# A hybrid decoder trunk on eight cores: sample taps in four parts, two additions to x moved, 31 taps in equal column blocks, constants on another queue

## What was changed

Five edits: the 31 taps in three nearly equal column blocks, with their eviction in two instructions; the sample taps of the last piece in four parts, two of them behind the B product; one addition to x ahead of the second convolution of the last feed-forward piece and one behind it; the constants issued by ScalarE, with the first tile of x loaded in halves; and one small activation ahead of the final rows.

```diff
     def tap_room(i):
-        if i == 4:
-            return mixF[:, 5 * W:6 * W], ((0, 8), (8, 16), (16, 24), (24, 31))
-        return mixF[:, 4 * W:6 * W] if i < 4 else mixF[:, 6 * W:8 * W], ((0, 16), (16, 31))
+        if i < 4:
+            return mixF[:, 4 * W:6 * W], ((0, 16), (16, 31))
+        first = 5 * W if i == 4 else 13 * W // 2
+        return mixF[:, first:first + W], ((0, 8), (8, 16), (16, 24), (24, 31))
...
     def _(sp):
-        sp.dma_start(out=identF[:], in_=ident_d).then_inc(*ident_in.hit("ident"))
-        sp.dma_start(out=cst[:], in_=cst_d).then_inc(*cst_in.hit("cst"))
-        sp.dma_start(out=vecs[:, 0:NVM], in_=vecs_d[0, :, 0:NVM]).then_inc(*mvec_in.hit(0))
         for ti, (src, r0, n, _c, _x) in enumerate(tiles):
...
+            if ti == 0:
+                for h in range(2):
+                    sp.dma_start(out=xin[0][:, h * 1024:h * 1024 + 1024], in_=src[r0:r0 + n, h * 1024:h * 1024 + 1024]).then_inc(*x_first[h].hit("x"))
+                continue
...
     def conv31(l, i):
-            blocks = cols(NP - LO)
+            blocks = [(0, 0, 348), (512, 348, 348), (1024, 696, NK - 696)]
             for q in range(8):
-                for c0, n in blocks:
+                for p0, c0, n in blocks:
                     for j in range(4):
                         u = u0 + 4 * q + c0
-                        ins = pe.matmul(ps[32 * j:32 * j + 32, c0:c0 + n], lhsT=tapm[:, 4 * q + j, :], rhs=slot(12 + j)[:, u:u + n],
+                        ins = pe.matmul(ps[32 * j:32 * j + 32, p0:p0 + n], lhsT=tapm[:, 4 * q + j, :], rhs=slot(12 + j)[:, u:u + n],
...
         for ti, (_s, _r, n, _c, _x) in enumerate(tiles):
-            pe.wait_ge(*x_in[ti % NXI].at(ti))
+            if ti > 0:
+                pe.wait_ge(*x_in[ti % NXI].at(ti))
             for half in range(2):
+                if ti == 0:
+                    pe.wait_ge(*x_first[half].at("x"))
...
     def conv_out(l, i):
-            act.activation(out=ccf(i)[:, c:NP - KEEP], in_=tile_of[("K", l, i)][:, 0:NP - LO], func=AF.Identity, bias=V("cb", i)).then_inc(*act_done.hit("K", l, i))
+            ps = tile_of[("K", l, i)]
+            act.activation(out=ccf(i)[:, 0:696].rearrange("p (b c) -> p b c", b=2), in_=ps[:, 0:1024].rearrange("p (b c) -> p b c", b=2)[:, :, 0:348],
+                           func=AF.Identity, bias=V("cb", i)).then_inc(*act_done.hit())
+            act.activation(out=ccf(i)[:, 696:NK], in_=ps[:, 1024:1024 + NK - 696], func=AF.Identity, bias=V("cb", i)).then_inc(*act_done.hit("K", l, i))
...
+        act.dma_start(out=identF[:], in_=ident_d).then_inc(*ident_in.hit("ident"))
+        act.dma_start(out=vecs[:, 0:NVM], in_=vecs_d[0, :, 0:NVM]).then_inc(*mvec_in[0].hit("v"))
+        act.dma_start(out=cst[:], in_=cst_d).then_inc(*cst_in.hit("cst"))
         act.wait_ge(*dve_done.at("eps"))
...
+        act.activation(out=ystat[:, 15:16], in_=epsT[:], func=AF.Ln).then_inc(*act_done.hit())
         for ti, (_c, n, _d, _r) in enumerate(rows_y):
...
                 v.tensor_tensor(out=by3(slot(kslot[4 + i])), in0=spread(tile_of[("B", l, i)], W), in1=by3(tb0[:, 0:W]), op=MUL).then_inc(*dve_done.hit("ev", "B", l, i))
+                if i == 0:
+                    taps(5, 2)
+                    taps(5, 3)
...
+                    if f == NF - 1 and side == 1:
+                        x_add(None, ("D", l, NG - 2, 0), 0)
                     conv3((tb0, tb1)[side], "f", l, (f, side), Eb, FS_OFF, "fw", uc)
                 if f == NF - 1:
-                    x_add(None, ("D", l, NG - 2, 0), 0)
+                    x_add(None, ("D", l, NG - 2, 1), 1)
...
-                            for dc in range(1 if g == NG - 2 else 0, 16):
+                            for dc in range(2 if g == NG - 2 else 0, 16):
```

More of the change, by code:

```diff
@@ L235, in _emit @@
     ident_in = sig("ident_landed", 16)
-    mvec_in = sig("mixer_vectors_landed", 16)
+    mvec_in = [sig(f"mixer_vectors_landed{k}", 16) for k in range(DEPTH)]
     fvec_in = sig("ffn_vectors_landed", 16)
@@ L239, in _emit @@
     x_in = [sig(f"x_landed{k}", 16) for k in range(4)]
+    x_first = [sig(f"x_first_half{k}_landed", 16) for k in range(2)]
     w_in = [sig(f"weights_landed{k}", 16) for k in range(NHALF)]
@@ L445, in _ @@
                 sp.wait_ge(*act_done.at("Q", l, 0))
-                sp.dma_start(out=vecs[:, 0:NVM], in_=vecs_d[l + 1, :, 0:NVM]).then_inc(*mvec_in.hit(l + 1))
+                sp.dma_start(out=vecs[:, 0:NVM], in_=vecs_d[l + 1, :, 0:NVM]).then_inc(*mvec_in[l + 1].hit("v"))
             for sg in range(11):
@@ L844, in _ @@
         for l in range(DEPTH):
-            act.wait_ge(*mvec_in.at(l))
+            act.wait_ge(*mvec_in[l].at("v"))
             for i in range(6):
@@ L912, in _ @@
             if l < LAST:
-                act.wait_ge(*mvec_in.at(l + 1))
+                act.wait_ge(*mvec_in[l + 1].at("v"))
                 for dc in range(16):
                     x_done(2 * l + 2, dc, "n1g", LO)
+        act.activation(out=ystat[:, 15:16], in_=epsT[:], func=AF.Ln).then_inc(*act_done.hit())
         for ti, (_c, n, _d, _r) in enumerate(rows_y):
@@ L964, in _ @@
         v.memset(epsT[:], EPS).then_inc(*dve_done.hit("eps"))
-        v.wait_ge(*mvec_in.at(0))
+        v.wait_ge(*mvec_in[0].at("v"))
         for ti, (_s, _r, n, col0, xd) in enumerate(tiles):
```

## The program it belongs to

```python
def hybrid_layer(x, states, weights):
    proj = rmsnorm(x, norm1_g) @ w_in                 # 2048 -> 4352, split into the parts below
    y_pool = ((mean_over(2, 4, 8, 16)(u_pool) - u_pool) @ pool_w) * pool_scale
    y_sconv = gate_b * causal_dwconv3(gate_c * h_b)   # 6 pieces of 128 channels
    v = glu_a * sigmoid(glu_g)                        # 6 pieces of 128 channels
    c_c = causal_dwconv31(v)                          # y[t] = sum over 31 taps of w[i] * ext[t + i]
    y_cconv = silu(rmsnorm(c_c + cconv_b, cconv_norm_g))
    x = x + concat(y_pool, y_sconv, y_cconv) @ w_out
    up = causal_dwconv3(rmsnorm(x, norm2_g) @ w_up)   # 2048 -> 2 * 5632
    return x + (silu(up[..., :5632]) * up[..., 5632:]) @ w_down
# two layers, then y = rmsnorm(x, final_norm_g); the last rows of every ext are outputs too
```

## The kernel as it stood

| | kernel before |
|---|---|
| time, median of 3 | 3261.53 us (3082.35 to 3344.79) |
| the profiled execution's own time | 3082.5 us |
| its span, slowest core | 3081.0 us (all cores 3077.6 to 3081.0) |
| mean granted TensorE clock, each core | 0.997 |
| busy PE / PEld | 3044.1 us (99%) / 1782.6 us (58%) |
| busy DVE / ACT / POOL | 1760.6 / 666.6 / 463.0 us |
| chain that ended last | PE 95%, DVE 2%, ACT 1%, issue 1% |
| matmuls of line 538 (input and up projections) | 1968.8 us busy |
| matmuls of line 706 / 683 (down and output products) | 674.4 / 255.9 us busy |
| matmuls of line 584 (31 taps) | 46.4 us busy, 1152 matmuls |
| transposes of line 621 (x at the start) | 26.1 us busy |

### Profiler output for the unedited kernel

The page is one execution under the profiler, slowest core; times in us unless marked ns, Lnnn a source line. Parts: engine busy times, 40 slices in busy tenths (PEclk is TensorE's granted clock), DMA queues, the critical chain, the costliest instruction groups (busy, mean ns, idle before and its releaser), DMA issues.

```text
span 3081.0 us, 48275 instructions; the slowest of 8 cores (3077.6 to 3081.0 us)
## 1 busy us (share of the span) xinstructions
PE 3044.1 (99%) x19254; PEld 1782.6 (58%) x19274; DVE 1760.6 (57%) x2125; ACT 666.6 (22%) x817; POOL 463.0 (15%) x430
## 2 busy tenths in 40 slices
PE   7999999999999999999999999999999999999998
PEld 6555555555555555555555555555555555555555
DVE  4876435762664476267678653376446626744753
ACT  4212123220221122022242212232112202201213
POOL 1111111111111111111211111111111111111120
PEclk9999999999999999999999999999999999999999
DMA  9876777767876876876897667777687677768783
GB/s 185 129 89 68 73 69 63 73 63 70 75 73 58 79 67 64 74 69 64 86 120 112 63 69 69 67 71 69 63 73 70 64 71 72 72 61 78 68 109 128
DMA packets 824882, 243.17 MB, mean 79 GB/s; under 512 B 803260, under 2 KB 815412, under 8 KB 822068
## 3 DMA queue, kind: packets, MB, share of 16 engines
q0 software_dynamic: 745632, 191.13, 67.8%
q1 hardware_dynamic: 70136, 40.60, 5.6%
q10 hardware_dynamic: 8892, 8.35, 1.2%
HBM read 403.56 MB, written 17.02 MB: 137 GB/s over the span
## 4 chain that ended last, share of the span: by engine, by line
PE 95%; DVE 2%; ACT 1%; issue 1%; DMA 0%; SPq 0%; DVEq 0%; ACTq 0%
PE ps L538 62%; PE ps L706 22%; PE ps L683 8%; PE ps L584 1%; PE ps L728 1%; DVE sb_mix L1000 0%; DVE sb_mix L1003 0%; DVE sb_mix L1007 0%; PE ps L621 0%; PE ps L721 0%; DVE sb_xT L968 0%; DMA sb_mix<-xp 0%; PE ps L563 0%; DMA sb_ar<-st_cconv 0%; DVE sb_ar L1182 0%
## 5 line engine op out<-in xcount | busy, mean ns | idle before, releaser
L538 PE MATMUL ps<-sb_hT,sb_wr 128*128 128x390 bf16 (+6 forms) x11700 | 1968.8, 329 | 6.1 <-DVE sb_mix L1119 4.0
L538 PEld LDWEIGHTS ps<-sb_hT,sb_wr 128*128 128x128 bf16 x11712 | 1133.0, 97 | 823.6 <-issue 13.7
L706 PE MATMUL ps<-sb_mix,sb_wr 128*128 128x390 bf16 x4032 | 674.4, 328 | 2.3 <-DVE sb_xT L950 2.3
L943 DVE SCALAR_TENSOR_TENSOR sb_ar<-sb_ar,sb_vecs 128x1040 f32<-128x1040 f32 (+1 forms) x752 | 571.2, 821 | 166.7 <-ACT sb_ar L817 164.5
L950 DVE TENSOR_TENSOR sb_xT<-ps,sb_xT 128x1170 f32<-128x1170 f32 x176 | 242.1, 1376 | 593.7 <-PE ps L706 415.2
L706 PEld LDWEIGHTS ps<-sb_mix,sb_wr 128*128 128x128 bf16 x4032 | 392.7, 97 | 282.7 <-issue 3.5
L817 ACT ACTIVATE sb_ar<-sb_ar,sb_vecs 128x1040 f32<-128x1040 f32 (+1 forms) x188 | 218.4, 1162 | 1292.5 <-DVE sb_ar L1154 1271.0
L481 POOL DMA_DIRECT2D sb_wr<-w_up x176 | 200.9, 1141 | 1132.7 <-PE ps L538 919.5
L1154 DVE TENSOR_TENSOR sb_ar<-ps,sb_R 128x1170 f32<-128x1170 f32 x176 | 242.3, 1377 | 192.0 <-PE ps L538 189.0
L683 PE MATMUL ps<-sb_mix,sb_wr 128*128 128x390 bf16 x1536 | 255.9, 328 | 0.0
L481 POOL DMA_DIRECT2D sb_wr<-w_down x144 | 143.8, 999 | 624.0 <-PE ps L706 348.3
(11 more groups left out here) (96 smaller groups left out, 965.7 us busy)
## 6 DMA issues: line engine op xcount, KB each, us to landing
sb_wr<-w_up POOLq DMA_DIRECT2D x176, 512.0 KB, 8.8
sb_wr<-w_in POOLq DMA_DIRECT2D x68, 512.0 KB, 7.9
sb_wr<-w_down POOLq DMA_DIRECT2D x96, 352.0 KB, 5.7
sb_wr<-w_out POOLq DMA_DIRECT2D x32, 512.0 KB, 8.2
sb_mix<-xp SPq DMA_DIRECT2D x8, 1024.0 KB, 10.4
sb_mix<-sb_ar ACTq DMA_DIRECT2D x96, 66.9 KB, 5.1
sb_mix<-sb_ar SPq DMA_DIRECT2D x96, 66.9 KB, 5.0
yp<-sb_mix SPq DMA_DIRECT2D x5, 1024.0 KB, 3.9
```

Source lines behind the costliest of these rows:

```text
L538: ins = pe.matmul(ps[:, p0:p0 + n], lhsT=wr[:, half * 8 + k, :], rhs=hT[:, k, lo + c0:lo + c0 + n], start=(k == 0), stop=(k == 15))
L706: ins = pe.matmul(ps[:, p0:p0 + n], lhsT=wr[:, half * 8 + k, :], rhs=slot((f0 + k) % 16)[:, c0:c0 + n], start=(k == 0), stop=(k == nf - 1))
L943: v.scalar_tensor_tensor(out=d, in0=ext[:, at[t]:at[t] + dn], scalar=V((wname, t), ci), in1=d, op0=MUL, op1=ADD).then_inc(*dve_done.hit("c ...
```

## Measured

Run time stayed within half a per cent, down by 0.36%.

| | before | after |
|---|---|---|
| time, median of 9 | 3082.4 us (3081.72 to 3645.89) | 3311.55 us (3070.51 to 3668.6) |
| ratio of undisturbed executions | | 0.9964, 95% interval 0.9949 to 0.9978 |
| the profiled execution's own time | 3082.5 us | 3070.51 us |
| its span, slowest core | 3081.0 us | 3068.9 us |
| cores, mean granted clock | 0.997 | 0.998 to 0.999 |

The median of all nine after, and the median before that stands in the first table, are no measure of the change: in many executions of either kernel one die ran at a lower granted clock, and the ratio leaves those out and rests on 3070.51, 3071.08 and 3071.59 us after and on six times from 3081.72 to 3082.72 us before. The change is worth 0.36% of 3082.4 us, 11 us; the two profiled spans differ by 12.1 us.

The account below looks back on a forecast made before the run. TensorE was taken to bound the kernel, with 95% of the chain that ended last. Terms 3.3 + 4.0 + 2.3 + 1.2 + 3.6 = 14.4 us, from 3082.5 us, gave 3068 us; range 3058 to 3081 us.

Parts of the forecast that it names:

- TensorE bounds the kernel: Whole kernel: TensorE is busy in 3044.1 of 3081.0 us, so only its few waits, start and 31-tap matmuls can shorten.
- Half of the sample taps behind the product with B: Last piece: TensorE waits 4.0 us for the product with B behind the sample taps; all 4.0 us go.
- Two additions to x inside the last feed-forward piece: Last feed-forward piece: moving the two additions to x inside it takes away TensorE's wait of 2.3 us.
- The early activation at the end: Final rows: the table loads before the first output row needs it; 1.2 us of the 1.5 us wait on final scaling.
- The 31 taps in equal blocks: Tap blocks of 96 matmuls: 24 passes of 348 columns replace sixteen of 512 and eight of 18; 3.6 us over twelve.
- The start: First x load: issued first, about 1.4 us; tile in halves, about 1.8 us; VectorE's later tiles follow; 3.3 us taken.
- The strongest way to slower: 348-column tap passes: non-overlapping 96 ns weight loads make 9.2 us per block, about 3135 us; slower by over 2% 0.02.

## Looking back

### Why the prediction was right, and where its terms were not

The forecast was 3068 us, 14.4 us less than the 3082.5 us of the profiled execution before. The time fell by 0.36%, 11 us, and the profiled execution took 3070.51 us, inside the range of 3058 to 3081 us. **The main cause is the place of the last piece's sample taps: with that part of the change alone the kernel took 0.9981 of its time (0.9970 to 0.9993), about 5.9 of the 11 us.** That the sum came near is in part luck: by the two timelines the start and the tap blocks were forecast 1.4 and 2.3 us too large and the sample taps 2.0 us too small, and the range allowed a gain of 1.5 to 24.5 us. The start was also run alone; the other parts are read from the two timelines only.

- *TensorE bounds the kernel, so only its waits, its start and the tap matmuls count.* Right. VectorE has more busy time after (1763.4 against 1760.6 us) and ScalarE too (668.9 against 666.6), and the waits listed show no new one outside the start.
- *Half of the sample taps behind the product with B: 4.0 us.* Right in mechanism, too small. The wait of 2.0 us went in both layers, but the lead grew by 2.25 and 3.97 us there, 6.0 us without the two tap blocks on the way. The term priced the wait alone. In layer 1 the granted clock had fallen to 0.69 behind the wait, and 48 matmuls took 9.82 instead of 8.16 us; with the taps moved alone they run at 1.00. With four smaller parts all left ahead of the product the wait grew from 2.0 to 3.9 us, the clock of the slowest core fell in both layers, and one execution took 3087.88 us.
- *Two additions to x inside the last feed-forward piece: 2.3 us.* Right: 1.45 us in layer 0 and 0.79 us in layer 1, 2.2 us by the two timelines. No run had this part alone.
- *The early activation at the end: 1.2 us.* Right: 1.28 us, the length of the table load that left the first row's chain. The Trainium skill (ScalarE: Activation LUTs, "What ACT_TABLE_LOAD costs") gives about 1283 ns for the load, and the trace agrees with 1.28 us; the 1380 ns of drain that the page adds did not show, as the load began 0.08 us after the instruction ahead of it.
- *The 31 taps in equal blocks: 0.3 us for each of twelve, 3.6 us.* This term failed. I set the 3.87 us of a block against its columns at full rate, about 3.5 us, and gave the whole difference to the eight short passes of 18 columns. The new block has no short passes and still takes 3.69 us from its first start to the next work (3.80 before): the last matmul is listed with 311 ns, though 348 columns at 2.4 GHz are 145 ns, and the run-out behind it is in every block. A listed block went from 3.87 to 3.76 us and the following work moved up by 0.11 us, 1.3 us in twelve. By the starts of the matmuls in the two traces, a pass of 512 columns is followed by the next after about 217 ns, one of 18 columns after about 28 ns and one of 348 columns after about 149 ns, which gives 16 x 217 + 8 x 28 - 24 x 149 = 120 ns: a short pass costs some 20 ns beyond its columns, not the 38 ns (0.3 us over eight) that the term had put on it. The Trainium skill (TensorE: Matmul & The Clock Gate, "Wait — 56ns, not 53.3ns?") says that starts of matmuls never come closer than about 25 ns however few the columns, and by its gaps the block would gain, as an estimate, 16 x 215.8 + 8 x 25 - 24 x 147.5 = 113 ns. The trace agrees for the passes, at 28 ns; the four matmuls of one pass, in different column groups, start up to some 20 ns apart, often less than 5.
- *The start: 3.3 us* (the two parts named for it, 1.4 and 1.8 us, make 3.2). Too large for the core that counts. The step that failed is that an earlier issue is an earlier landing, from which the later tiles follow. The load of x is issued at 1.07 instead of 2.46 us, and the halving did its part: TensorE began at 8.41 instead of 10.38 us, while the second half landed at 9.9 us. But the second tile, issued 1.0 us earlier, landed at 14.2 instead of 13.5 us (in the median of the eight cores 13.3 instead of 13.1). TensorE waited 2.35 us for it and began it 0.45 us ahead of before. The lead is 0.7 us at the first projection and 1.9 us at the first tap block. With the start alone changed, the slowest core led by 0.6 us at the first tap block and the median core by 3.5 us; most of the difference is the granted clock of the first projections, 0.85 on that slowest core against 0.98 on another, and the time, 3081.93 us in one execution, can't be told from the 3081.37 to 3083.05 us before.
- *The strongest way to slower, weight loads that no longer overlap.* It did not come: they take 96 ns as before, and the blocks got shorter.

That the start is worth 1.9 us in the whole change rests on one trace of each kernel; between the cores of one execution the first tap block starts up to 7 us apart, and with the taps alone moved, the start unchanged, the slowest core came to it 1.1 us earlier than before, so this share is not settled.

### What to carry to other kernels

Where TensorE waits in the middle of a long stretch, price the wait with the granted clock of the stretch behind it: here 2.0 us cost 3.7 in one layer and 2.0 in the other. Read a block's cost from the start of the block to the start of the next work, not from its listed duration, before pricing its short passes. A first load that is moved forward is worth only what the landing of the loads behind it allows, here of the second tile, and on eight cores only what the slowest core keeps.

### What the runs showed of the hardware

- The same wait of 2.0 us was followed by a slow stretch on all eight cores in layer 1 (granted clock 0.83 to 0.86 from 1710 to 1720 us) and on two of eight in layer 0 (0.93 from 200 to 225 us, the other six 1.00). With the wait at 3.8 to 3.9 us it fell in layer 0 on all eight (0.91 from 205 to 225 us) and in layer 1 on seven; one kept 1.00.
- The identity, 64 KB, landed 1.8 to 2.0 us after its issue, by core, as the first load on SyncE's queue before. On ScalarE's queue beside the loads of x it took 4.3 to 8.2 us, by core, in the two executions with the new start, and came within 1.1 us of the first half of the first tile on every core. The second tile of x, issued 1.0 us earlier, landed no earlier (13.3 us in the median of the cores, 13.1 before). The Trainium skill (DMA: Bandwidth & Descriptors, "Queues, rings and completion order") says that a DMA engine takes packets from its queues in turn; a small load that shares the engines with megabytes of x is in line with that, and no run here isolates it.
